# A hybrid decoder kernel with expert gathers: GpSimd keeps only the gathers, ScalarE uses one table set for log and exp, TensorE has four banks in each ring until the first expert row, and the weight stream drops its blank columns and rows

## What was changed

There are four parts.

1. `squares` and `gated` leave GpSimd, whose program then holds gathers alone. `squares` goes to ScalarE as an activation `Square`, at the stage `dl` of the next round (and at `t` for the last head); `gated` goes to VectorE, at the stage `cg`, behind the copy of stage `td` and ahead of the round's next score steps.
2. ScalarE loads the set that holds both log and exp by hand, ahead of a wait, when the set loaded last was another; the compiler still places the loads for Sigmoid, Silu and Gelu.
3. Until row 0 the rings A and D have four banks each: their own two and the halves of `Y` and of `XP`. From row 0 on they have two as before. Row 0's first matmul waits until ring A's last use of `Y` is read.
4. The narrow features and gates are stored without the blank columns (an item is 2048, 1152, 1024 or 1536 columns), and the output projection's items are loaded in two transfers, 96 partitions of 2048 columns and 128 partitions of 512.

```diff
 def item_width(i):
-    if I_WOUT <= i < I_Q or i >= I_PG:
+    if i >= I_PG:
         return WSLOT
+    if i < I_V:
+        return KT * sum(FEATCOLS[i])
+    if I_GATE <= i < I_WOUT:
+        return KT * sum(GATECOLS[i - I_GATE])
...
-        BANKS = {"A": A, "D": DB}
+        BANKS = {"A": A + [Y[:, 0:512], Y[:, 512:1024]], "D": DB + [XP[:, 0:512], XP[:, 512:1024]]}
...
             def bank(ring, *name):
                 j = COUNT[ring]
...
-                n = len(BANKS[ring])
-                if j >= n:
-                    pe.wait_ge(free[ring], j - n + 1)
-                return BANKS[ring][j % n]
+                k = j % banks["in use"]
+                if LATEST[ring][k] is not None:
+                    pe.wait_ge(free[ring], LATEST[ring][k] + 1)
+                LATEST[ring][k] = j
+                PLACE[name] = BANKS[ring][k]
+                return PLACE[name]
...
-                if j == 0 and v:
+                if v == 0:
+                    pe.wait_ge(free["A"], max(LATEST["A"][2:]) + 1)
+                elif j == 0:
                     pe.wait_ge(sems["y_read"], groups_before(v))
...
+                if name[0] == "wout":
+                    sp.dma_start(WR[0:96, at % SLOTW, 0:2048], wstream[L, i, 0:96, 0:2048]) \
+                        .then_inc(w_loaded[at % SLOTW], 16)
+                    sp.dma_start(WR[:, at % SLOTW, 2048:2560], wstream[L, i, :, 2048:2560]) \
+                        .then_inc(w_loaded[at % SLOTW], 16)
+                    return
...
         def _(pool):
-            def mixer(s):
...
-            pool.wait_ge(sems["consts_loaded"], 64)
-            work = Paced(beside(mixer, embedding))
-            work.run(-1)
             for t in range(-max(RU, RV), NTICK):
-                if t >= 0:
-                    work.run(t - 1)
...
+            def logs_and_exponentials():
+                if not tables["both"]:
+                    nc.scalar.preload_act_table_set("natural_log_exp_and_others")
+                tables["both"] = True
+
+            def other_functions():
+                tables["both"] = False
...
                 def pexp(step):
                     wd = 4 * quarter(step)[1] + 4
+                    logs_and_exponentials()
                     act.wait_ge(sems["min_ready"], 16 * s + step + 1)
...
+                def squares(hd):
+                    rows, t = 96 if hd < 8 else 128, ORDER.index(hd)
+                    if (t or s) and roots(hd) is RS:
+                        act.wait_ge(sems["on_scaled"], 10 * s + t)
+                    if 4 <= hd < 8:
+                        wait_emptied(act, "mu", s, hd)
+                    nc.scalar.activation(roots(hd)[0:rows, 0:w], OT[0:rows, hd, 0:w], ACT.Square) \
+                        .then_inc(sems["sq_ready"], 1)
...
                     yield "dl", s, i
+                    if i:
+                        act.drain()
+                    for hd in heads_before(i):
+                        squares(hd)
...
+                def gated(hd):
+                    rows = 96 if hd < 8 else 128
+                    wait_emptied(dve, "g", s, hd)
+                    dve.drain()
+                    nc.vector.tensor_tensor(OT[0:rows, hd, 0:w], OT[0:rows, hd, 0:w], Z[0:rows, ZGATE[hd], 0:w],
+                                            ALU.mult).then_inc(sems["on_ready"], 1)
...
+                    for hd in heads_before(i):
+                        yield "cg", s, hd
+                        gated(hd)
                     for h in range(2):
                         for step in STEPS[i + 1][h:h + 1] if i < 5 else []:
                             yield "sc", s, step
```

More of the change, by code:

```diff
@@ L55 @@
 NSMALL = 268
+FEATCOLS = [[16 if n == "glr" else 128 for n in FEATURES[2 * j:2 * j + 2]] for j in range(7)]
+GATECOLS = [[96 if hd < 8 else 128 for hd in ORDER[2 * j:2 * j + 2]] for j in range(5)]
 def item_width(i):
-    if I_WOUT <= i < I_Q or i >= I_PG:
+    if i >= I_PG:
         return WSLOT
+    if i < I_V:
+        return KT * sum(FEATCOLS[i])
+    if I_GATE <= i < I_WOUT:
+        return KT * sum(GATECOLS[i - I_GATE])
     return 512 if I_Q <= i < I_PG and (i - I_Q) % 3 == 2 else 2048
@@ L491, in _ @@
         def _(pe):
+            banks = {"in use": 4}
             def bank(ring, *name):
@@ L526, in mixer, with project @@
                 w, tiles = WIDTH[hf], TILES[hf]
-                def project(wt, c, *name):
-                    wv = wt[:, 0:2048].rearrange("p (k n) -> p k n", k=KT)
+                def project(wt, cols, c, *name):
+                    n, at = sum(cols), sum(cols[:c])
+                    wv = wt[:, 0:KT * n].rearrange("p (k n) -> p k n", k=KT)
                     b = bank("A", *name)
                     for k in range(KT):
-                        last = nc.tensor.matmul(b[:, 0:w], wv[:, k, c * 128:(c + 1) * 128], XT[:, k, 0:w],
+                        last = nc.tensor.matmul(b[0:cols[c], 0:w], wv[:, k, at:at + cols[c]], XT[:, k, 0:w],
                                                 start=(k == 0), stop=(k == KT - 1))
@@ L851, in _ @@
             work.run(-1)
+            banks["in use"] = 2
             for t in range(NTICK):
@@ L991, in _ @@
         def _(pool):
-            def mixer(s):
[L993 to L1017, removed]
-                    for hd in heads_before(i):
-                        yield "cg", s, hd
-                        gated(hd)
-                yield "t", s
-                wait_emptied(pool, "o", s, SEQ[-1], 1)
-                for hd in HEADS[SEQ[-1]]:
-                    squares(hd)
-                yield "tg", s
-                for hd in HEADS[SEQ[-1]]:
-                    gated(hd)
-            def embedding(e):
-                yield from ()
             def fetch(ring, table, fetched, places, i):
@@ L1062, in _ @@
                     fetch_v(t + RV - LAG)
-            work.run()
         @block.scalar
@@ L1217, in mixer @@
                                 pexp(step + 1)
+                yield "t", s
+                act.drain()
+                for hd in HEADS[SEQ[-1]]:
+                    squares(hd)
                 yield "tm", s
@@ L1640, in mixer @@
                     head_norm(hd)
+                yield "tg", s
+                for hd in HEADS[SEQ[-1]]:
+                    gated(hd)
                 for c in range(4):
@@ L1937, in pairs @@
         return out
[L1939 to L1944 removed]
+    tiles = {"hf0": pairs(2576, 64, 0), "hf1": pairs(2576, 64, 1), "glr": w_in[:, :, 1152:1168],
              "hq0": pairs(2320, 64, 0), "hq1": pairs(2320, 64, 1), "gk0": pairs(192, 48, 0),
@@ L1948 @@
              "rk1": pairs(1360, 48, 1)}
-    feat = np.concatenate([tiles[n] for n in FEATURES] + [np.zeros((DEPTH, D, 128), f32)], axis=2)
+    feat = np.concatenate([tiles[n] for n in FEATURES], axis=2)
     vals = np.concatenate([w_in[:, :, 384:768], w_in[:, :, 1552:1936], w_in[:, :, 2832:3088]], axis=2)
-    gate = np.concatenate([wide(1936 + 96 * h, 96, 1) for h in range(4)]
-                          + [wide(768 + 96 * h, 96, 1) for h in range(4)]
-                          + [pairs(3088, 64, 0), pairs(3088, 64, 1)], axis=2)
+    gate = np.concatenate([w_in[:, :, 1936:2320], w_in[:, :, 768:1152]] + [pairs(3088, 64, 0), pairs(3088, 64, 1)], axis=2)
     ws = np.zeros((DEPTH, ITEMS, 128, WSLOT), f32)
@@ L1961, in put, with narrow @@
         ws[:, first:first + n, :, :2048] = v.reshape(DEPTH, n, 128, 2048)
-    put(0, feat)
+    def narrow(first, m, cols):
+        at = 0
+        for i, n in enumerate(sum(c) for c in cols):
+            v = m[:, :, at:at + n].reshape(DEPTH, KT, 128, n).transpose(0, 2, 1, 3)
+            ws[:, first + i, :, :KT * n] = v.reshape(DEPTH, 128, KT * n)
+            at += n
+    narrow(0, feat, FEATCOLS)
     put(I_V, vals)
-    put(I_GATE, gate)
+    narrow(I_GATE, gate, GATECOLS)
     for j in range(8):
```

35 lines of the change are left out of this document (25 added, 10 removed).

## The computation

```python
for i in range(DEPTH):                                   # DEPTH = 2, x is (520, 1024)
    mix, ... = mixer_block(x, ...)                       # 10 heads: 4 GLA, 4 retention, 2 x 2 HGRN2
    x = layer_norm(ALPHA * x + mix, ln1_g[i], ln1_b[i])
    x = layer_norm(ALPHA * x + peer_ffn(x, ...), ln2_g[i], ln2_b[i])
    x = x + (p[i] @ ple_proj[i]) * sigmoid(x @ ple_gate[i])

# mixer_block: z = x @ w_in; gates g = log_sigmoid(...); chunked recurrence with decays exp(b_i - b_j)
#   o = rms_norm(o) * silu(gate)    (mean of squares, then (mean + eps) ** -0.5)
#   mix = concat(heads) @ w_out
# peer_ffn: 8 heads pick 16 experts each out of 16384 (two top-16 searches over 128 keys)
act = gelu(einsum('thkd,td->thk', u_tab[expert], x))     # 128 gathered rows of 1024 per token
out = einsum('thk,thkd->td', softmax(best) * act, v_tab[expert])
```

## Where the time went without the edit

| | us |
|---|---|
| median of 3 runs | 3754.88 |
| lowest and highest run | 3752.61, 3756.08 |
| the profiled execution | 3750.21 |
| its span, first to last instruction | 3748.4 |

### Its profile

How to read it: one execution, slowest core, us unless ns; L and a number is a source line. 1 busy time by engine, 2 the same in 40 slices (tenths; PEclk the granted TensorE clock), 3 DMA queues, 4 the chain that set the end, 5 groups by cost and what they waited for, 6 DMA issues and landing times.

```text
span 3748.4 us, 48936 instructions
## 1 busy us (share of the span) xinstructions
PE 2961.1 (79%) x17640; PEld 2406.6 (64%) x17640; DVE 2524.7 (67%) x6173; ACT 1794.9 (48%) x2141; POOL 2056.0 (55%) x2164
## 2 busy tenths in 40 slices
PE   8787587888988589788889579888898767686767
PEld 7566475676767477655678467677777656554645
DVE  2543878786467986857756896577747888846542
ACT  2331244555455445544654444555545556434544
POOL 0000455766665554765665655565666576657763
PEclk9778798988889599778899689988899868667878
DMA  5013898999999999988999989998999999989996
GB/s 187 34 54 110 300 357 323 390 344 345 399 410 382 349 346 362 396 339 286 369 410 405 394 301 363 348 384 319 363 384 409 410 375 396 403 336 409 410 411 245
DMA packets 331074, 1270.41 MB, mean 339 GB/s; under 512 B 38336, under 2 KB 39616, under 8 KB 313808
## 3 DMA queue, kind: packets, MB, share of 16 engines
q0 software_dynamic: 299520, 1090.65, 76.0%
q1 hardware_dynamic: 31312, 176.64, 12.1%
HBM read 1259.70 MB, written 7.44 MB: 338 GB/s over the span
## 4 chain that ended last, share of the span: by engine, by line
PE 46%; DVE 19%; DMA 11%; ACT 7%; DVEq 6%; issue 5%; POOL 5%; ACTq 0%; SPq 0%; POOLq 0%
PE A L532 15%; PE Y L828 11%; DMA GV<-in_vtab,IDX 6%; DVE GU L1779 6%; DMA GU<-in_utab,IDX 5%; PE D L749 4%; ACT GV L1274 4%; PE A L565 2%; POOL GV L1035 2%; POOL GU L1035 2%; PE A L725 2%; PE A L809 2%; PE D L584 2%; PE D L857 1%; DVEq L1687 1%
## 5 line engine op out<-in xcount | busy, mean ns | idle before, releaser
L828 PE MATMUL Y<-C,GV 128*128 128x128 f32 x8192 | 1325.7, 320 | 534.1 <-ACT GV L1274 512.5
L828 PEld LDWEIGHTS Y<-C,GV 128*128 128x128 f32 x8192 | 1125.1, 166 | 740.8 <-ACT GV L1274 647.2
L1779 DVE SCALAR_TENSOR_TENSOR GU<-GU,XP 128x1024 f32<-128x1024 f32 x1024 | 1224.9, 1213 | 335.1 <-DMA GU<-in_utab,IDX 331.3
L1274 ACT ACTIVATE GV<-GV,WGT 128x1024 f32<-128x1024 f32 x1024 | 1145.1, 1141 | 567.5 <-DMA GV<-in_vtab,IDX 554.8
L1035 POOL DMA_INDIRECT GU<-in_utab,IDX x1024 | 985.6, 962 | 749.9 <-DVE GU L1779 416.0
L1035 POOL DMA_INDIRECT GV<-in_vtab,IDX x1024 | 981.2, 958 | 612.8 <-PE Y L828 367.5
L532 PE MATMUL A<-XT,WR 128*128 128x264 f32 (+1 forms) x2496 | 605.9, 400 | 33.2 <-issue 14.8
L532 PEld LDWEIGHTS A<-XT,WR 128*128 128x128 f32 x2496 | 490.9, 201 | 112.6 <-issue 20.8
L749 PE MATMUL D<-WR,R 96*128 96x256 f32 (+3 forms) x800 | 188.7, 393 | 3.2 <-POOL R L1009 3.2
L749 PEld LDWEIGHTS D<-WR,R 96*128 96x128 f32 (+3 forms) x800 | 139.9, 179 | 42.4 <-POOL R L1009 4.7
L809 PE MATMUL A<-WR,XT 128*128 128x256 f32 (+1 forms) x640 | 159.6, 407 | 0.7 <-ACT XT L1075 0.7
(11 more groups left out here) (219 smaller groups left out, 3081.0 us busy)
## 6 DMA issues: line engine op xcount, KB each, us to landing
WR<-in_wstream SPq DMA_DIRECT2D x96, 1024.0 KB, 8.0
WR<-in_wstream SPq DMA_DIRECT2D x36, 1280.0 KB, 9.5
GU<-in_utab,IDX POOLq DMA_INDIRECT x1024, 8.1
GV<-in_vtab,IDX POOLq DMA_INDIRECT x1024, 8.1
R<-in_lnp SPq DMA_DIRECT2D x14, 512.0 KB, 7.2
SS<-in_st_in SPq DMA_DIRECT2D x12, 384.0 KB, 6.2
out_st_s<-SS SPq DMA_DIRECT2D x12, 384.0 KB, 6.8
WR<-in_wstream SPq DMA_DIRECT2D x16, 256.0 KB, 6.3
```

Of the source, the lines that this page charges most:

```text
L828: last = nc.tensor.matmul(Y[:, c], row[:, c], ident, start=(j == 0 and k % 4 == 0), stop=(j == SLOTS - 1 and k % 4 == 3), is_transpose=True)
L1274: nc.scalar.activation(row, row, ACT.Copy, scale=WGT[:, g % 2, j:j + 1]).then_inc(sems["v_scaled"], 1)
L1779: nc.vector.scalar_tensor_tensor(out=u, in0=u, scalar=1.0, in1=XP[:, :], op0=ALU.mult, op1=ALU.mult, accum_out=SCORE[:, g % 2, j:j + 1]) \
```

## Measured

The edit saved 0.71% of the run time.

The changed kernel takes 3720.1 us (median of 9 runs, 3713.78 to 3735.88) against 3752.61 us before (9 runs): a ratio of 0.9929, 95% interval 0.9911 to 0.9946, about 27 us faster. Measured a second time on another occasion it was 0.9944 (0.9932 to 0.9957). The prediction was 23 us, 3732 us. The mean of the two measurements gives 24 us, so the sum was right; several of its terms were not, as the experiments show.

What follows compares the result with a forecast made beforehand. No engine is always busy; stretches are paced by gathers, VectorE or short waits between engines, so only loads on the path count. Prologue -3 and row stage -20 give -23: 3732 us from 3754.9, range 3716 to 3746, eight in ten 3700 to 3770.

Steps and rivals of the forecast that it cites:

- ScalarE's 119 us: Whole kernel: 93 table loads removed, 1.283 us each; counted only where an engine waits behind a load.
- the beat: Rival, rounds: engines wait in turn, so a load in any place stretches the tick; 3688 us, chance 0.15.
- the drain: Rival, row stage: each table switch also holds ScalarE for a drain, doubling its cost; about 3640 us, chance 0.02.
- Table loads in the row stage, 17 us: Row stage: exp loads right behind a log vanish, -17 us; another 20 us of loads moved ahead of waits counted nothing.
- The prologue, 3.2 us: Ahead of the first gather: -3.7 bank waits, -1.3 and -0.6 table loads, +2.4 gating on VectorE; -3.2 us.
- the bank waits: Prologue gate projections of three rounds: four banks remove waits of 1.58, 1.57 and 0.53 us, -3.7 us.
- my 146.4: Prologue round at 128.54: next score step's sum starts at 146.4 instead of 144.01, behind VectorE's gating; costs 2.4 us.
- Bytes, 8 us: Row stage: output projection's narrower loads save 3 x 1.05 MB where DMA engines are full; -8 us.
- GpSimd -3: Row stage: gating and squares leave GpSimd, 41 us of work, 3.6 us of it in the chain; -3 us.
- VectorE and ScalarE +8: Row stage: gating work on VectorE +4, its waits there +3, squares on ScalarE +1.
- The rival in which the gating holds VectorE back: Row stage: 2.4 us lost in each of 15 rounds plus 16 us new VectorE work; 3776 us, chance 0.16.
- The absorbed case: Rival, row stage: load and byte gains vanish in waits for gathers; 3750 to 3758, say 3754 us, chance 0.15.

Runs made afterwards that it cites:

- u_tables: Changed kernel with the table loads left to the compiler, 274 instead of 181: 0.9975 of before.
- early_only: Changed kernel with the common log and exp table set in the prologue only, 254 loads: 0.9986 of before.
- lazy: Changed kernel with the hand-made table load behind the wait instead of ahead of it, still 181 loads: 0.9969 of before.
- u_stream: Changed kernel with the blank columns and rows back in the weight stream, 12.3 MB more: 0.9906 of before.
- u_pool: Changed kernel with squares and gating back on GpSimd: 0.9917 of before.
- g_pool: Changed kernel with the gating back on GpSimd and the squares left on ScalarE: 0.9928 of before.
- two: Kernel before with only the common table set and four banks added: 0.9933 of before.
- g_late: Changed kernel with VectorE's gating behind the round's score steps instead of ahead of them: 0.9937 of before.
- o_tables: Kernel before with only the common log and exp table set added, 181 loads instead of 274: 0.9942 of before.

## Looking back

### Why the prediction was right, and where its terms were not

**The whole**: 23 us forecast, 27 and 21 measured. Right, with some luck in it: 8 us off for the stream and 8 us on for VectorE and ScalarE are both terms that no run shows, and they cancel.

**The bound.** That only the loads on the path count, and not ScalarE's 119 us, held. The two rivals that would have made more of them, the beat and the drain, are out: u_tables is 14 us slower, not 40 to 60, and the 77 loads by hand have 2.1 us of idle time ahead of them. The Trainium skill (ScalarE: Activation LUTs, What ACT_TABLE_LOAD costs) adds a drain of some 1.38 us to a switch of sets; the trace doesn't agree for this kernel, since every group of loads has a mean of 1.283 us, and the 77 by hand have no more than these 2.1 us ahead of them.

**Table loads in the row stage, 17 us.** early_only gives 16 (9 to 22 by the two intervals). The size was right, its reasons half: I took the loads that are gone in full and those moved ahead of a wait at nothing. By lazy the moved ones are worth 9 us of the whole, which leaves some 7 us for the gone ones, less than their share of the chain; that another path ended soon behind some of them is the likely reason, but not shown. The two errors cancelled, and that is luck. The range that I gave for the moved ones, 0 to 20 us, held.

**The prologue, 3.2 us.** Some 5 us by early_only, with what little GpSimd's part and the stream's do in the row stage. The first gather says 12.0 and 15.8, 12.9 for banks alone, but 5.0 for early_only, whose prologue is the same program. The terms: the bank waits went as I said, only by part 2 as well as by part 3; with the two long ones went 1.5 us each of a lower clock behind them, which I had not counted; and the gating on VectorE did hold the first score step back, from a projection that began 2.2 us earlier to a sum that started where it had (139.17 against 139.20). But the next step's sum stood at 143.69, not at my 146.4: `low` ran while TensorE still summed, and the exp found its table loaded (it begins at 140.61 instead of 141.00).

**Bytes, 8 us.** Wrong: u_stream can't be told from the changed kernel. The step that failed was the place of the bytes: I put the output projection's items into the stretch at a share of 1.02, and three of the second mixer's four are issued ahead of it, the fourth at 1000.0. They are loaded in the rounds, where PE is busy for 86% and the share is 0.94. By my own rule for features and gates they were then to be taken at nothing.

**GpSimd -3, VectorE and ScalarE +8.** u_pool, g_pool and two put the move at nothing that can be measured; they test the sum of these terms, and not each by itself. I had set limits for myself. The first: more than 20 us of idle time at the gating in the row stage would make the forecast wrong. It was 80.6 us in 22 waits there, and the forecast held. The limit was badly chosen: that idle time took the place of other waits for TensorE (g_late). The second was rounds that shrink by more than 10 us, where I expected 2 to 4 each: at 2460 to 2760 they shrink by 12 us in the changed kernel and 9 in its second trace, and at 660 to 960 they grow by 8 and 3. So the stages moved by more than I thought, against each other, and single stretches of one trace were no fit test of a sum of 23 us. The rival in which the gating holds VectorE back had its mechanism right in one place, with 5 to 9 us lost at rows 128 to 160, and its price wrong: it took every round for a loss, and rows 672 to 704 give much of it back.

The absorbed case has a slip of its own: its 3754 is added up from the profiled execution's 3750.2; from the median of 3754.9 it is 3759.

So my sum of -17 -8 +5 -3 was, as far as the runs can tell it apart, -16 for the loads in the row stage, about -5 for the prologue, and nothing for stream, gating and squares. The -16 and the -5 add up to the second measurement's 21 by the way they are taken; o_tables, the common set alone, gives 22 by itself.

### What to carry to other kernels

A table load is worth what the wait in front of it is worth: put it ahead of the wait for its input, and pick a set that holds both functions; here 77 loads, 98.8 us, cost 9 us less merely for standing on the other side of their waits. Where a wait has two causes, a short ring and a late reader, either remedy removes it, and the second one adds nothing: run each part alone before adding their terms. Before bytes are priced at the rate of a stretch, look up when their transfers are issued: here most of them lay outside the full stretch, and 12.3 MB cost nothing that can be measured. And idle time on an engine is not a cost until another engine is shown to wait for it.

### What the runs showed of the hardware

TensorE's granted clock in the prologue differs between executions of the same instructions. Up to 340 us the changed kernel had a mean of 0.86, its second trace 0.87, and early_only, with the same program up to there, 0.83:

```profile
0.00:340.00 340.00, 278.36 (x1566) 220.76 (x1567) 135.57 (x298) 79.09 (x149) 0.20 (x4) 0.86 0.24 84
```

```profile
0.00:340.00 340.00, 279.60 (x1526) 221.76 (x1527) 133.77 (x287) 77.09 (x146) 0.20 (x4) 0.83 0.25 81
```

The first gather came at 348.26, 344.41 and 355.20 us, in that order, 11 us apart at most. The second round shows how. Its gate projection runs at a clock of 1.00 in both kernels, but the output of `h` = 1 behind it, the same instructions, took 1.36 us in the changed kernel and 2.42 us in early_only, without an idle time of more than 0.17 us since the projection:

```profile
175.83 1.36 PE L742 MATMUL Y<-R 64*96 64x16 f32 x14
```

```profile
174.21 2.42 PE L742 MATMUL Y<-R 64*96 64x16 f32 x14
```

From this round's gate projection to the next one's it is 32.4 us in the changed kernel and 37.5 in early_only. o_tables has the slow form too (37.5 us, as before the change with 37.3), so what it wins at the wait and in the projection is gone within the round. Which of the two levels (1.2 and 2.4 GHz) is granted changes at places that move from one execution to the next. A gain of a few us in a stage with short idle times can't be read from one trace of it.
